# Output projection of a hybrid decoder block by tile pairs, as a seven-product 2x2 block form in float32

**Profiler page.** One profiled execution on the slowest core, in us unless ns is written; L12 is line 12 of the kernel. 1 busy time (PEld: TensorE's weight loads), 2 busy tenths in 40 slices (PEclk: granted clock), 3 DMA queues, 4 the chain that ended last, 5 costly groups with the idle time before them and its releaser, 6 DMA issues. The chain is left out here.

```text
span 2393.7 us, 33341 instructions
## 1 busy us (share of the span) xinstructions
PE 2159.0 (90%) x9900; PEld 1219.4 (51%) x9901; DVE 1212.8 (51%) x2404; ACT 904.2 (38%) x2111; POOL 481.2 (20%) x370
## 2 busy tenths in 40 slices
PE   5999989999999898797999998999939998999980
PEld 2666634444455446796777775555523333333320
DVE  4344346766345743455888776777742222222223
ACT  1333121111233411124778774443314434444434
POOL 0000042422111102344334210011122222222220
PEclk8999999999999999898999999999969999999995
DMA  8444113322266646975233325454546889888738
GB/s 345 150 150 158 62 65 115 127 101 88 86 193 219 195 144 197 297 238 197 85 95 102 102 92 166 151 160 150 184 179 196 271 278 309 282 280 303 204 77 298
DMA packets 181587, 424.45 MB, mean 177 GB/s; under 512 B 41384, under 2 KB 81192, under 8 KB 167544
## 3 DMA queue, kind: packets, MB, share of 16 engines
q1 hardware_dynamic: 159208, 352.88, 42.5%
q0 software_dynamic: 13472, 45.26, 8.2%
q10 hardware_dynamic: 8816, 25.18, 3.0%
HBM read 303.13 MB, written 124.85 MB: 179 GB/s over the span
## 5 line engine op out<-in xcount | busy, mean ns | idle before, releaser
L2343 PE MATMUL ps<-big,bias 128*64 x672 | 301.7, 602 | 2.9 <-DVE ex_wgu L2435 2.1
L2344 PE MATMUL ps<-ex_wgu,bias 128*64 128x512 f32 x672 | 301.7, 603 | 0.0
L345 PE MATMUL ps<-cp_wt,big 128*128 128x344 f32 x768 | 226.5, 455 | 0.0
L1861 PE MATMUL ps<-w_out,mo_yt 128*128 128x512 f32 x512 | 224.1, 595 | 0.0
L345 PEld LDWEIGHTS ps<-cp_wt,big 128*128 128x128 f32 x768 | 146.5, 192 | 77.4 <-issue 5.0
L1593 PE MATMUL ps<-at_v,at_pt 128*128 128x128 f32 (+1 forms) x1200 | 182.3, 290 | 0.0
L2343 PEld LDWEIGHTS ps<-big,bias 128*64 128x64 f32 x672 | 89.6, 138 | 181.5 <-issue 181.5
L1659 ACT ACTIVATE at_p<-at_p,at_low 128x256 f32<-128x256 f32 (+1 forms) x384 | 174.0, 456 | 19.7 <-DVE at_low L1622 19.4
L2394 ACT COPY ex_wgu<-big 128x4096 f32 x42 | 151.5, 3608 | 61.9 <-issue 32.9
L1593 PEld LDWEIGHTS ps<-at_v,at_pt 128*128 128x128 f32 x1200 | 148.8, 191 | 45.7 <-issue 36.1
L2355 PE MATMUL ps<-w_out,bias 128*64 x336 | 153.2, 598 | 2.6 <-DVE mod L2419 1.5
(11 more groups left out here) (345 smaller groups left out, 3717.9 us busy)
## 6 DMA issues: line engine op xcount, KB each, us to landing
big<-in_w_gate_up SPq DMA_DIRECT2D x32, 2048.0 KB, 11.1
w_out<-in_w_down SPq DMA_DIRECT2D x32, 1024.0 KB, 6.2
cp_w<-in_w_ada SPq DMA_DIRECT2D x24, 1024.0 KB, 5.4
ch_d<-pc_cv SPq DMA_DIRECT2D x20, 1024.0 KB, 4.3
at_v<-v_d SPq DMA_DIRECT2D x27, 512.0 KB, 3.9
o_d<-at_o SPq DMA_DIRECT2D x48, 264.0 KB, 2.1
mo<-o_d SPq DMA_DIRECT2D x16, 792.0 KB
pc_qkv<-ch_d SPq DMA_DIRECT2D x16, 768.0 KB, 5.4
```

The source lines that it names most:

```text
L345: last = nc.tensor.matmul(ps[:, ROW_A + g, 0:THIRD], m.ht[:, k, t * P:(t + 1) * P], wt[:, k, g * THIRD:(g + 1) * THIRD], start=(k == 0), s ...
L1861: last = nc.tensor.matmul(ps[:, 2 + 2 * b + n, :], yt[:, b, k, :], w[:, k, n * BANK:(n + 1) * BANK], start=(k == 0), stop=(k == KD - 1))
L2343: nc.tensor.matmul(ps[0:HB, 2 + b, :], xt[:, b, k, 0:HB], wgu[:, bass.ds(at * WGU + k * 2 * DE, 2 * DE)], start=(k == 0), stop=(k == KD - 1))
L2344: last = nc.tensor.matmul(ps[HB:P, 2 + b, :], xt[:, b, k, HB:P], wgu2[:, b, k, :], start=(k == 0), stop=(k == KD - 1))
```

**Starting point.**

- median of 3 runs: 2395.69 us (2386.22 to 2396.47)
- the profiled execution: 2395.45 us, span 2393.7 us
- TensorE busy over the span: 2159.0 us, 90%
- VectorE, ScalarE, GpSimd busy: 1212.8, 904.2, 481.2 us
- matmuls of the projection, first and last start: 1464.0 and 1746.3 us

**Task.**

```python
y = jnp.concatenate([oa, ob], axis=-1)          # (2048, 1024): DeltaNet heads, attention heads
x = x + gt_a * (y @ w_out)                      # w_out (1024, 1024), gt_a one gate per column
h = rmsnorm(x, norm_ffn) * (1.0 + sc_f) + sh_f
x = x + gt_f * hierarchical_moe(h, ...)         # top-1 group, top-2 experts inside it
```

**Modification.** From the second pair on (pairs 1 to 7), two tiles are taken together as the two block rows of a 2x2 block product: the left factor is two row tiles by two halves of the contraction (4 steps each), the right factor is `w_out` cut into four blocks of 512x512. The four output blocks are made from seven products of 4 steps each instead of eight. The sums of the weight blocks (`t1` to `t4`) are made once by GpSimd at the start of the stage, those of the transposed rows (`s2` to `s4`, and one in place) for every pair, also by GpSimd. VectorE adds the products out of PSUM, and GpSimd adds three shared sums to `x` (`lift`). The first pair keeps the old form. The gate is multiplied into `w_out` by GpSimd during attention, so that VectorE no longer multiplies each result by it. The order of work on all engines goes by pairs, written out without loops, and both tiles of the last pair are routed after its last product. The transposed rows and the sums lie in `big`, so the first loads of expert weights wait for the sixth and the seventh product of the last pair.

```diff
+    def gate_rows(unit):
+
+        run, i, j = unit
+        if not isinstance(i, int) or i or run is RUNS[0]:
+            return ()
+        return {(NT, 0): (0,), (NT, 1): (1,), (2 * NT, 0): (2, 3), (2 * NT + 1, 0): (4,), (2 * NT + 1, 1): (5,), (3 * NT - 1, 0): (6, 7)}[run[0], j]
...
+                        for k in gate_rows(unit):
+                            pool.wait_ge(*later_in.n(4))
+                            nc.gpsimd.tensor_tensor(m.w_out[:, k, :], m.w_out[:, k, :], m.mod[:, 2 * D:3 * D], ALU.mult).then_inc(*w_scaled.inc)
+                pool.wait_ge(*w_scaled.n(KD))
...
+        tw = m.big[:, 0:4 * KH * BANK].rearrange("p (j k n) -> p j k n", j=4, k=KH)
+        yt = m.big[:, 8 * D:12 * D].rearrange("p (d b k n) -> p d b k n", d=2, b=2, k=KD)
+        sy = m.big[:, 12 * D:15 * D].rearrange("p (d j k n) -> p d j k n", d=2, j=3, k=KH)
+        p1, u2, u3 = R.sb("p1", [P, BANK]), R.sb("u2", [P, BANK]), R.sb("u3", [P, BANK])
...
+                for q in range(1, PAIRS):
+                    if q + 1 < PAIRS:
+                        load_y(0, q + 1)
+                        load_y(1, q + 1)
+                    load_x(1, q)
+                    load_x(0, q)
                 for e in range(NWB):
+                    if e in (0, 2):
+                        sp.wait_ge(*prod_done.n(steps_done(PAIRS - 1, 6 + e // 2)))
...
+                def mixed_columns():
+                    b11, b12, b21, b22 = (w[:, k * KH:(k + 1) * KH, n * BANK:(n + 1) * BANK] for k in range(2) for n in range(2))
+                    t1, t2, t3, t4 = (tw[:, j, :, :] for j in range(4))
+                    nc.gpsimd.tensor_tensor(t1, b12, b11, ALU.subtract).then_inc(*tw_ready.inc)
+                    pool.wait_ge(*tw_ready.n(1))
+                    nc.gpsimd.tensor_tensor(t2, b22, t1, ALU.subtract).then_inc(*tw_ready.inc)
+                    pool.wait_ge(*tw_ready.n(2))
+                    nc.gpsimd.tensor_tensor(t3, b22, b12, ALU.subtract).then_inc(*tw_ready.inc)
+                    nc.gpsimd.tensor_tensor(t4, b21, t2, ALU.subtract).then_inc(*tw_ready.inc)
+
+                def mixed_rows(q):
+                    one, two = yt[:, q % 2, 0, :, :], yt[:, q % 2, 1, :, :]
+                    s2, s3, s4 = (sy[:, q % 2, j, :, :] for j in range(3))
+                    for b in range(2):
+                        pool.wait_ge(*yt_ready[b].n(q + 1))
+                    if q >= 3:
+                        pool.wait_ge(*prod_done.n(steps_done(q - 2, STEPS_Q)))
+                    nc.gpsimd.tensor_tensor(s3, one[:, 0:KH, :], two[:, 0:KH, :], ALU.subtract).then_inc(*sy_step.inc)
+                    pool.wait_ge(*sy_step.n(3 * (q - 1) + 1))
+                    nc.gpsimd.tensor_tensor(two[:, 0:KH, :], two[:, 0:KH, :], two[:, KH:, :], ALU.add).then_inc(*sy_step.inc)
+                    pool.wait_ge(*sy_step.n(3 * (q - 1) + 2))
+                    nc.gpsimd.tensor_tensor(s2, two[:, 0:KH, :], one[:, 0:KH, :], ALU.subtract).then_inc(*sy_step.inc)
+                    pool.wait_ge(*sy_step.n(3 * (q - 1) + 3))
+                    nc.gpsimd.tensor_tensor(s4, one[:, KH:, :], s2, ALU.subtract).then_inc(*sy_ready.inc)
+
+                def lift(q, n, b, col, by, read):
+                    pool.wait_ge(*sum_read.n(READS * (q - 1) + read))
+                    pool.wait_ge(*x_in[b].n(q + 1))
+                    to = x[:, b, col * BANK:(col + 1) * BANK]
+                    nc.gpsimd.tensor_tensor(to, to, by[:, :], ALU.add).then_inc(*lifted.inc)
+
+                def scatter(q):
                     pool.wait_ge(*pos_ready.n(q + 1))
-                    pool.sem_inc(seen, 1)
                     for n in range(2):
                         for t in range(2):
                             pool.indirect_dma_start(out=flat, out_offset=bass.IndirectOffsetOnAxis(ap=dest[:, n, t:t + 1].bitcast(U32), axis=0),
                                                     in_=slots[:, n, t, :], in_offset=None).then_inc(slot_out, 16)
+
+                def scatter_landed(q):
                     pool.wait_ge(slot_out, q * 64 + 64)
                     pool.sem_inc(*scattered.inc)
+
+                mixed_columns()
+                mixed_rows(1)
+                for q in range(1, PAIRS):
+                    lift(q, 1, 0, 1, u2, 1)
+                    lift(q, 2, 1, 0, u2, 1)
+                    if q >= 2:
+                        scatter(q - 2)
+                    lift(q, 3, 1, 1, u3, 2)
+                    if q >= 2:
+                        scatter_landed(q - 2)
+                    if q + 1 < PAIRS:
+                        mixed_rows(q + 1)
+                for q in range(PAIRS - 2, PAIRS):
+                    scatter(q)
+                    scatter_landed(q)
...
-                    b1, q1 = before(b, q)
-                    pe.wait_ge(*yt_ready[b1].n(q1 + 1))
+                    pe.wait_ge(*yt_ready[1 - b].n(q + b))
...
+                def product(q, bank, lhs, rhs, fresh):
+                    for k in range(KH):
+                        last = nc.tensor.matmul(ps[:, bank, :], lhs[:, k, :], rhs[:, k, :], start=(fresh and k == 0), stop=(k == KH - 1), skip_group_check=(not fresh))
+                    last.then_inc(*prod_done.inc)
+
+                def bank_free(q, b, read):
+
+                    if q == 1:
+                        pe.wait_ge(*x2_ready[b].n(1))
+                    else:
+                        pe.wait_ge(*sum_read.n(READS * (q - 2) + read))
...
+                    turn_y(b, 1)
+                for q in range(1, PAIRS):
+                    d, more = q % 2, q + 1 < PAIRS
+                    one, two = yt[:, d, 0, :, :], yt[:, d, 1, :, :]
+                    s2, s3, s4 = (sy[:, d, j, :, :] for j in range(3))
+                    b21, b22 = w[:, KH:, 0:BANK], w[:, KH:, BANK:]
+                    t1, t2, t3, t4 = (tw[:, j, :, :] for j in range(4))
+                    pe.wait_ge(*yt_ready[0].n(q + 1))
+                    bank_free(q, 0, 3)
+                    product(q, 2, one[:, 0:KH, :], w[:, 0:KH, 0:BANK], True)
+                    if q >= 2:
+                        places(q - 2)
+                    pe.wait_ge(*sy_ready.n(q))
+                    pe.wait_ge(*tw_ready.n(4))
+                    product(q, 3, s2, t2, True)
+                    if q >= 2:
                         pe.wait_ge(*ranks_ready.n(q - 1))
-                    turn_h(b, q - 1)
-                    if is_tile(t, NT - 1):
-                        break
-                    out(b, q)
-                    logits(b, q - 1)
-                    if b == 0 and not early(t):
-                        places(q - 2)
+                    turn_h(1, q - 1)
+                    pe.wait_ge(*p1_ready.n(q))
+                    product(q, 2, one[:, KH:, :], b21, False)
+                    logits(1, q - 1)
+                    bank_free(q, 1, 5)
+                    product(q, 4, s3, t3, True)
+                    turn_h(0, q - 1)
+                    bank_free(q, 1, 6)
+                    product(q, 5, two[:, 0:KH, :], t1, True)
+                    logits(0, q - 1)
+                    if more:
+                        turn_y(0, q + 1)
+                    pe.wait_ge(*sum_read.n(READS * (q - 1) + 2))
+                    product(q, 4, two[:, KH:, :], t4, False)
+                    if more:
+                        turn_y(1, q + 1)
+                    pe.wait_ge(*sum_read.n(READS * (q - 1) + 4))
+                    product(q, 5, s4, b22, False)
                 q = PAIRS - 1
-                pe.wait_ge(*yt_ready[1].n(q + 1))
-                pe.wait_ge(*x2_ready[1].n(q))
-                part(1, range(KD), range(1)).then_inc(*half_done.inc)
-                logits(1, q - 1)
-                turn_h(0, q)
-                part(1, range(KD), range(1, 2)).then_inc(*w_done[1].inc)
-                logits(0, q)
                 places(q - 1)
                 pe.wait_ge(*ranks_ready.n(q))
                 turn_h(1, q)
                 logits(1, q)
+                turn_h(0, q)
+                logits(0, q)
...
-                def gated(b, lo, hi):
-                    link(V.tensor_tensor(h[:, b, lo * BANK:hi * BANK], ps[:, 2 + 2 * b + lo:2 + 2 * b + hi, :].rearrange("p n w -> p (n w)"), gate[:, lo * BANK:hi * BANK], ALU.mult))
-                    return V.tensor_tensor(x[:, b, lo * BANK:hi * BANK], x[:, b, lo * BANK:hi * BANK], h[:, b, lo * BANK:hi * BANK], ALU.add)
-
-                def add_out(b, q):
-                    dve.wait_ge(*w_done[b].n(q + 1))
+                def add_out(b):
+                    dve.wait_ge(*w_done[b].n(1))
+                    dve.wait_ge(*x_in[b].n(1))
+                    V.tensor_tensor(x[:, b, :], x[:, b, :], ps[:, 2 + 2 * b:4 + 2 * b, :].rearrange("p n w -> p (n w)"), ALU.add).then_inc(*x2_ready[b].inc)
+
+                def second_sum(q):
+                    dve.wait_ge(*prod_done.n(steps_done(q, 2)))
+                    dve.wait_ge(*p1_ready.n(q))
+                    dve.wait_ge(*lifted.n(LIFTS * (q - 1)))
```

(202 more changed lines are left out.)

32 lines of the change are left out of this document (12 added, 20 removed).

**Estimate beforehand.** TensorE was taken as the bound, busy all 50 us of the stretch. The saving less first pair, waits and end, 24.5 - 2.5 - 4 - 4 = 14 us, gave 2382 us, 8 times in 10 between 2371 and 2400.

**After the run.** Slower: a run takes 1.4% more time than it did.

| | before | after |
|---|---|---|
| median | 2395.57 us | 2429.2 us (2424.02 to 2433.0) |
| ratio to before | | 1.0143, 95% interval 1.0124 to 1.0162 |
| span of the profiled execution | 2393.7 us | 2429.5 us |

The kernel became slower by 34 us, though it does 56 matmul instructions less. The two groups answer to the earlier trace rows: the first line counts the four products of a pair whose two factors both lie in `big`, the second the other three. With the first pair's 64 instructions they are 456 instead of 512. The rows of the pairs have the columns of the earlier trace rows.

A forecast was written before the change was run, and what follows sets the result against it.

The forecast's parts named there:

- The saving: TensorE's product stream: 28 matmuls instead of 32 a pair, over seven pairs 56 instructions at 0.438 us, giving 24.5 us.
- GpSimd's work: Output stage: seven 512-wide operations, about 9 us a pair, beside scatters; four weight sums, about 18 us, hidden behind first pair.
- chain of four row sums: GpSimd, between a pair's last transposes and its second product: 5.1 us, covered by two products of 3.5 us each.
- VectorE stays about even, near 27 us a pair: VectorE in the pairs: loses the gate multiply but reads seven products; near 27 us against an ideal pair of about 31.5 us.
- Waits in the pairs: Between the products and VectorE's additions: about 4 us in all, taken off the gain.
- strongest other outcome: In-order handovers between TensorE, VectorE and GpSimd stall every pair by 4 us or more: 2406 us; chance of slower 0.10.
- The first pair: Start of the stage: filling the first pair costs 2 to 3 us, entered as 2.5 us.
- The end: After the last product: both tiles routed, second transpose and router product partly exposed, 12 MB of expert weights loading; about 4 us.
- The gate in attention: GpSimd's gate multiplies during attention should hide; no cost entered in the sum.

**Why the prediction was wrong.**

**The main cause.** The saved matmuls are real, but GpSimd's new arithmetic holds VectorE off, and TensorE then waits for what VectorE delivers late. From its first transposes to the first expert matmul the stage took 367.6 instead of 335.8 us, 31.8 us more: 11.5 us in the first pair, 13.1 us in the seven pairs of the new form and 7.2 us behind the last product. The rest of the difference between the profiled executions is a start 1.7 us later and 2.3 us more behind the first expert matmul, both unexplained.

With GpSimd's row sums and additions narrowed to 2 or 8 columns the seven pairs took 224.9 us instead of 256.3 us (243.2 us in the old form): 31.4 us, of which 6.6 us are a wait for GpSimd's own chain of sums and the slow product behind it. With the four weight sums left out the first pair took 35.7 us instead of 52.9 us: 17.2 us. Together, 48.6 us, they are more than the 31.8 us lost. Added to the old kernel and read by nothing, the four weight sums alone lengthened the same stretch by 15.7 us and the kernel by a ratio of 1.0073.

**The saving: right.** The prediction took 56 instructions at 0.438 us as 24.5 us. With GpSimd's work narrowed, and with ScalarE's copy of the router's results moved ahead, a pair took 31.5 us, all of it TensorE at the full clock, and the seven pairs 218.4 us instead of 243.2 us: 24.8 us.

**GpSimd's work: priced at the wrong engine.** The prediction counted about 9 us a pair and 18 us for the weight sums as GpSimd's own time, and called the latter hidden behind the first pair. This is the step that failed. The durations were right (four sums of 4.5 us). But while each ran, one of VectorE's small operations took 3.4 to 4.4 us instead of 0.12 to 0.18 us, the first normed tile was ready 17 us later (1.7 us of it is the later start of the stage), and TensorE stood 16.7 us. So of their 18 us 17.2 us reached the first pair. The chain of four row sums, called covered by two products, was covered to within 0.2 us in six pairs, though it lasted 6.2 instead of 5.1 us. In the first of the seven pairs only one product stands ahead of it, so TensorE stood 4.8 us and the product behind took 5.4 instead of 3.6 us. The Trainium skill, in "SBUF — State Buffer", section "Who interferes with whom", states that a VectorE instruction with two SBUF inputs contends with a GpSimd instruction that reads SBUF, and that a copy or a tensor-scalar operation can contend too. The traces agree: the addition of two SBUF tiles took 4.42 us for 8 columns beside GpSimd's 4.49 us, the copy 4.36 us for 2 columns, and the additions that read PSUM stayed at 684 ns.

**"VectorE stays about even, near 27 us a pair": wrong.** It had 30.2 us of work in a pair, and 26.5 us with GpSimd's work narrowed. Its weighing operation (the attention branches times their weights, 128x512) went from 687 to 947 ns and the addition of the norm's shift (128x1024) from 1224 to 1698 ns. Seven additions of GpSimd for each of six pairs, put into the old kernel, raised VectorE's work in a pair from 27.5 to 32.6 us, the seven pairs from 243.2 to 254.0 us and the time by a ratio of 1.0066: the old order had no room for them either, though VectorE's busy share of 38 us in 50 looked like room.

**Waits in the pairs: 4 us allowed, 37.9 us measured (256.3 - 218.4).** The 37.9 us are the seven pairs against those of the variant that has both GpSimd's pair work narrowed and ScalarE's order changed; the 4.8 us for GpSimd's chain are among them. About 25 us are standing and 13 us slower work: TensorE was busy for 231.4 of 256.5 us. The largest wait, 3.6 to 4.1 us in five pairs, comes from a 0.17 us copy of the router's results (the logits) that ScalarE does 7 us late, since its fixed order puts it behind the squares that wait for VectorE's weighing. Moved ahead, with nothing else changed, it brought the kernel from 2429.2 to 2414.5 us, and its ratio to the old kernel from 1.0143 to 1.0068. The two causes overlap: the order alone gives back 12.9 us of the pairs, GpSimd alone 31.4 us, both 37.9 us. The prediction named this side, stalls of 4 us a pair and 2406 us in all, as its strongest other outcome, but with GpSimd's and VectorE's handovers as the mechanism and a tenth of a chance. Compared pair with pair in the traces, the loss was 6.0 us (37.5 against 31.5), and over the seven it was 5.4 us a pair. After each such stand TensorE's clock was low for a while (a granted clock of 0.57 over 3.6 us behind a wait of 3.8 us), and that price was not in the sum.

**The first pair: 2 to 3 us allowed, 11.5 us measured** (52.9 against 41.4 us). The weight sums add 17.2 us. Without them the first pair was 5.7 us shorter than in the old kernel (35.7 us). By the two timelines that is mainly a stand of 3.8 us for VectorE before one set of transposes, which the old order has and the new one does not, and one set of transposes of the router's input (1.9 us there) that the new order moves into the next pair.

**The end: 4 us allowed, 7.2 us measured** (58.4 against 51.2 us), read from the traces alone. Both tiles are routed behind the last product instead of one. The second tile's transposes, copy and router matmuls follow the first's, at the lower clock: the last router matmuls end 18.9 us behind the last product instead of 12.7 us. That more expert weights load there (15.2 MB moved in this stretch instead of 6.8 MB) was not tested by itself; the steps behind the router differ by 1 us.

**The gate in attention: not separated.** The multiplication of `w_out` by the gate was called hidden in attention. The stage starts 1.7 us later than before in the profiled execution, and 0.6 to 4.5 us later with the variants of the changed kernel; but with the two variants of the old kernel, which has no such multiplies, it starts 2.2 and 4.2 us later too. A cost of that size stays open.

**What to carry to other kernels.**

Work moved to GpSimd is not free because GpSimd is idle: if it reads SBUF while VectorE works on two SBUF inputs, count what it takes from VectorE. Here 18 us of long GpSimd operations beside small ones of VectorE cost 17.2 us, and about 9 us in a pair raised VectorE's work by 3.7 us (30.2 against 26.5 us). Look first at whether VectorE's results are awaited then. In an engine's fixed order, look for a short operation that frees a PSUM bank and stands behind one that waits for another engine. When TensorE's work shrinks, redo the sum for the next engine with all its waits; VectorE, busy for 79% of a pair, had no room for 5 us more.

**What the runs showed of the hardware that was not expected.**

- A VectorE operation of 2 columns (0.17 us alone) lasted 4.36 us beside one GpSimd instruction of 4.54 us: each of the four operations held in this way lasted for what was left of GpSimd's instruction, whatever its own size, so long GpSimd instructions were the worst partners for a chain of small VectorE operations. Not every small operation was held: two tensor-scalar operations of one column took 0.34 us together while GpSimd's third sum ran, as they did in the old kernel.
- It works both ways: the last of GpSimd's row sums took 2.13 us instead of 1.27 us beside VectorE's 1024-wide operations, in every pair.
- A stand of 3.8 us made the next eight matmuls take 4.91 us instead of 3.6 us; with waits of 1.0 us (GpSimd's work narrowed) they kept 3.6 us. A short wait was not always free: with seven additions a pair in the old kernel, a stand of 0.9 us was followed by 3.4 us at a granted clock of 0.52, and eight transposes took 1.97 instead of 1.07 us.
